# Late conditioning product of a hybrid HGRN2/pooling backbone: accumulated on VectorE instead of by one-column matmuls on TensorE

**Profiler page.** The page is one execution under the profiler, slowest core; times in us unless marked ns, Lnnn a source line. Parts: engine busy times, 40 slices in busy tenths (PEclk is TensorE's granted clock), DMA queues, the critical chain, the costliest instruction groups (busy, mean ns, idle before and its releaser), DMA issues.

```text
span 2283.8 us, 31581 instructions
## 1 busy us (share of the span) xinstructions
PE 2174.0 (95%) x12258; PEld 1580.2 (69%) x12258; DVE 1339.5 (59%) x2357; ACT 863.5 (38%) x1888; POOL 461.4 (20%) x439
## 2 busy tenths in 40 slices
PE   5799999999999999999999999999989999998998
PEld 2577777777777777777777777767766666665675
DVE  7747547638638638737727728755554546374444
ACT  5744344334434434424424424444432221314221
POOL 2021221222222222222222221000043223100110
PEclk7999999999999999999999999999999999999999
DMA  6210110110011010011011010253321111114443
GB/s 257 90 40 29 33 42 29 33 42 29 27 47 31 26 47 31 26 44 33 26 44 33 22 47 22 90 169 131 129 76 46 52 47 39 51 41 133 138 138 120
DMA packets 106757, 144.55 MB, mean 63 GB/s; under 512 B 7136, under 2 KB 74224, under 8 KB 105584
## 3 DMA queue, kind: packets, MB, share of 16 engines
q1 hardware_dynamic: 99648, 125.72, 16.9%
q10 hardware_dynamic: 6960, 16.80, 1.9%
HBM read 108.91 MB, written 33.57 MB: 62 GB/s over the span
## 4 chain that ended last, share of the span: by engine, by line
PE 85%; DVE 5%; ACT 5%; issue 3%; DMA 1%; SPq 0%; ACTq 0%; DVEq 0%
PE bank L1209 23%; PE bank L1210 22%; PE bank L1214 21%; PE bank L1340 3%; PE bank L1335 3%; PE bank L1355 3%; PE bank L1455 2%; PE bank L1366 2%; PE bank L1308 1%; PE bank L1319 1%; DVE xa L995 1%; DMA ada_sb<-in_ada_w 1%; ACT junk L362 1%; ACT hf L386 1%; ACT xa L664 1%
## 5 line engine op out<-in xcount | busy, mean ns | idle before, releaser
L1209 PE MATMUL bank<-h_hi,w_hi 128*128 128x512 f32 (+1 forms) x1472 | 567.0, 390 | 0.0
L1210 PE MATMUL bank<-h_hi,w_lo 128*128 128x512 f32 (+1 forms) x1472 | 548.2, 377 | 0.0
L1214 PE MATMUL bank<-h_lo,w_bf 128*128 128x512 bf16 (+1 forms) x1472 | 329.2, 366 | 0.0
L1209 PEld LDWEIGHTS bank<-h_hi,w_hi 128*128 128x128 f32 x1472 | 278.4, 189 | 46.7
L1210 PEld LDWEIGHTS bank<-h_hi,w_lo 128*128 128x128 f32 x1472 | 278.5, 189 | 45.4
L1214 PEld LDWEIGHTS bank<-h_lo,w_bf 128*128 128x128 bf16 x1472 | 129.2, 98 | 157.7 <-issue 41.9
L647 ACT ACTIVATE xa<-bank 128x512 f32<-128x512 f32 (+1 forms) x144 | 82.5, 573 | 366.3 <-PE bank L1214 366.3
L1209 PE MATMUL bank<-wo_hi,og_hi 128*128 128x512 f32 x512 | 207.2, 405 | 11.9 <-DVE wo_lo L1084 7.8
L1038 DVE SCALAR_TENSOR_TENSOR w_st<-w_st,cv,bank 128x128 f32<-128x128 f32 x560 | 193.5, 346 | 23.7
L1210 PE MATMUL bank<-wo_hi,og_lo 128*128 128x512 f32 x512 | 202.0, 395 | 0.0
L553 POOL TENSOR_TENSOR q<-qp,cv 128x512 f32<-128x512 f32 x64 | 77.6, 1213 | 580.3 <-PE bank L1340 329.3
(11 more groups left out here) (163 smaller groups left out, 3700.5 us busy)
## 6 DMA issues: line engine op xcount, KB each, us to landing
w_raw<-in_w_in SPq DMA_DIRECT2D x80, 256.0 KB, 2.9
ada<-in_ada_late SPq DMA_DIRECT2D x128, 128.0 KB, 2.1
ada_sb<-in_ada_w SPq DMA_DIRECT2D x8, 1024.0 KB, 11.9
xt<-in_x SPq DMA_DIRECT2D x16, 512.0 KB, 6.2
gated_scratch<-o_t ACTq DMA_DIRECT2D x32, 256.0 KB, 2.4
og<-gated_scratch SPq DMA_DIRECT2D x16, 512.0 KB, 4.0
xr<-in_x SPq DMA_DIRECT2D x16, 512.0 KB, 4.8
x_scratch<-xr ACTq DMA_DIRECT2D x16, 512.0 KB, 2.6
```

What stands on the lines that cost most here:

```text
L1209: pe.matmul(out_ap, hi, m_hi, start=start, stop=False)
L1210: pe.matmul(out_ap, lo, m_hi, start=False, stop=False)
L1214: return pe.matmul(out_ap, bf, m_lo, start=False, stop=stop)
```

**Timings so far.**

| | us |
|---|---|
| median of 3 runs | 2286.93 |
| lowest, highest | 2284.34, 2288.14 |
| the profiled execution | 2285.61 |
| its span | 2283.8 |
| TensorE matmul busy (PE) | 2174.0 (95%) |
| VectorE busy (DVE) | 1339.5 (59%) |
| ScalarE busy (ACT) | 863.5 (38%) |
| GpSimd busy (POOL) | 461.4 (20%) |
| late matmuls with `ada` as weights, x512, median of one | 0.25 |

**Reference program.**

```python
def _adaln(cond, w, b):
    mod = jax.nn.silu(cond) @ w + b
    return jnp.split(mod[:, None, :], 3, axis=-1)

def reference(x, c, ctx, c_ctx, ada_w, ada_b, ...):
    for i in range(DEPTH):                      # DEPTH = 2
        shift, scale, gate = _adaln(c, ada_w[i], ada_b[i])
        hx = rmsnorm(x, norm_w[i]) * (1.0 + scale) + shift
        if is_hgrn:
            s_f, s_b = hgrn2_final_states(hc, hgrn_w_in[j], lbs[j])
            x = x + gate * hgrn2_mixer(hx, hgrn_w_in[j], lbs[j], hgrn_gnorm_w[j], hgrn_w_out[j], s_f, s_b)
        else:
            x = x + gate * pool_mixer(hx, rows, GRID_W, pool_w_in[j], pool_w_grp[j], pool_scale[j], pool_w_out[j])
    return rmsnorm(x, final_norm_w)
```

**Patch.** The late conditioning is laid out the other way round: head h now computes 512 of the 4096 outputs (two halves of 256) over all eight blocks of 128 inputs. VectorE multiplies each 128x256 piece by a column of `silu(c)`, one scalar per partition, and adds it to the half's accumulator `lacc`. Two pieces are done per step in steps 1 to 9 (4 to 12 in the first head), one near the top of the step and one at its end. Once per half TensorE sums the accumulator over the partitions with two matmuls against a column of ones, at steps 8 and 12 (11 and 14 in the first head). The pieces have two buffers; to make room, the ring of weight halves has four slots instead of five, and each point of the schedule cuts a slice's own two halves. `late` is updated at step 16, and the final transpose of `late` is at step 17.

```diff
--- before.py
+++ after.py
@@ -55,7 +55,21 @@
 
 NLATE = 16
 LCOL = 4 * D // NLATE
-L0 = 2
+
+
+def late_index(st, first, top):
+
+    i = 2 * (st - (4 if first else 1)) - (1 if top else 0)
+    return i if 0 <= i < NLATE else None
+
+
+def late_sum_at(st, first):
+
+    return {11: 0, 14: 1}.get(st) if first else {8: 0, 12: 1}.get(st)
+
+
+LATE_ADD = 16
+LATE_OUT = 18
 
 
 def width(blk):
@@ -80,9 +94,9 @@
 
 
 
-CUTS = {0: [(0, 3), (0, 4)], 5: [(0, 5), (0, 6)], 9: [(0, 7), (0, 8)],
-        14: [(0, 9), (1, 0)], 19: [(1, 1), (1, 2)]}
-RING = 5
+CUTS = {0: [(0, 2), (0, 3)], 5: [(0, 4), (0, 5)], 9: [(0, 6), (0, 7)],
+        14: [(0, 8), (0, 9)], 19: [(1, 0), (1, 1)]}
+RING = 4
 
 
 def hybrid_kernel(nc, x, ctx, ada_w, ada_late, vecs, w_in, w_out, pool_w_in, pool_w_grp, pool_w_out,
@@ -135,6 +149,7 @@
         rstd = place("rstd", [P, 3, 18], FP32)
         late = place("late", [P, 4 * KT], FP32)
         reset = place("reset", [P, BLK], BF16)
+        one_col = place("one_col", [P, 1], FP32)
         held = cursor[0]
 
 
@@ -145,6 +160,10 @@
         w_lo = place("w_lo", [P, RING, 4, P], FP32R)
         w_bf = place("w_bf", [P, RING, 4, P], BF16)
         w_raw = place("w_raw", [P, 2, 4, P], FP32)
+        extra_at = cursor[0]
+        lacc = place("lacc", [P, 2, LCOL], FP32)
+        ada1_b = place("ada1_b", [P, LCOL], FP32)
+        cursor[0] = extra_at + 10 * P * 4
         v_tok = place("v_tok", [P, 18, P], FP32)
         kp_at = cursor[0]
         kp = place("kp", [P, 2, BLK], FP32)
@@ -166,9 +185,12 @@
         ge = place("ge", [P, NF, 9], FP32)
         cv = place("cv", [P, NF, 8], FP32)
         late_at = cursor[0]
-        ada1 = place("ada1", [P, LCOL], FP32)
+        ada1_a = place("ada1_a", [P, LCOL], FP32)
+        ada1 = (ada1_a, ada1_b)
+        late_end = cursor[0]
         cursor[0] = late_at
         grow = place("grow", [4 * KT, P], FP32)
+        assert cursor[0] <= late_end
         cursor[0] = kp_at
         v_t = place("v_t", [P, BLK], FP32)
 
@@ -264,13 +286,13 @@
                     hf_ready h_ready w_cut w_part proj_done proj_read v_tr v_ready clamped ln1p sg_ready f_ready
                     k_ready lf_ready scanned centred e1_ready e_ready gates_x small x_done kt_tr kt_ready a_done
                     a_masked u_done w_step q2_ready o_done o_read sq_ready o_tr rs_ln rs_ready og_mul og_ready
-                    late_mm late_sum late_tr late_row gate_out gate_in late_in ohi_ready olo_ready obf_ready
+                    late_acc late_mm late_sum late_tr late_row gate_out gate_in ohi_ready olo_ready obf_ready
                     obf0_ready yg_ready wo_cut wo_ready y_done x1_ready nrm_act xn_ready tr1_done hf1_ready
                     h1_ready pw_cut pw_part pl_chain p_ready y_mm y_read pclamped pln1p psg_ready gy_ready inv_in
                     fw_in zero_done fin_act head_vec c1_chain xn0 gy_mul0 h1_hi_ready cv_ready qp_ready h_mod""".split():
             s[n] = sem(n)
 
-        for n, slots in (("ada_in", KT), ("x_in", 8), ("raw_in", 2), ("og_out", NBLK), ("ot_in", 2), ("xr_in", 3),
+        for n, slots in (("ada_in", KT), ("late_in", 2), ("x_in", 8), ("raw_in", 2), ("og_out", NBLK), ("ot_in", 2), ("xr_in", 3),
                          ("x1_out", 3), ("praw_in", 2), ("wgrp_in", 2), ("gy_out", 2 * NBLK), ("wo_in", 4), ("out_done", 3)):
             for i in range(slots):
                 s[f"{n}{i}"] = sem(f"{n}{i}")
@@ -410,13 +432,12 @@
             load_half(0, 1)
             for t in range(2, 8):
                 load_x0(sp, t)
-            load_half(0, 2)
 
             def load_late(h, i):
 
-                need(sp, "late_mm", NLATE, h, i)
-                sp.dma_start(ada1[:, :], ada_late[bass.ds(h, 1), i, :, :].rearrange("a p n -> (a p) n")
-                             ).then_inc(s["late_in"], 16)
+                need(sp, "late_acc", NLATE, h, i - 1)
+                sp.dma_start(ada1[i % 2][:, :], ada_late[i % KT, bass.ds(h * 2 + i // KT, 1), :, :].rearrange("a p n -> (a p) n")
+                             ).then_inc(s[f"late_in{i % 2}"], 16)
 
             def head(h, first, last):
                 for st in range(NG):
@@ -426,8 +447,9 @@
                     if first and st == 0:
                         for t in range(8, NT0):
                             load_x0(sp, t)
-                    if L0 <= st + 1 < L0 + NLATE:
-                        load_late(h, st + 1 - L0)
+                    for i in (late_index(st, first, False), late_index(st + 1, first, True)):
+                        if i is not None:
+                            load_late(h, i)
             heads(sp, head)
 
 
@@ -518,7 +540,7 @@
             def cut_half(h, m):
 
                 need(pool, f"raw_in{m % 2}", 8 * NHALF, h, 16 * (m // 2 + 1))
-                b = m % RING
+                b = (NHALF * h + m) % RING
                 prev = m - RING
                 if prev >= 0:
                     need(pool, "proj_done", NG, h, LAST_OF[SLICES[prev // 2]] + 1)
@@ -532,7 +554,7 @@
                 pool.tensor_tensor(w_lo[:, b, :, :], raw, w_hi[:, b, :, :].bitcast(FP32),
                                    ALU.subtract).then_inc(s["w_cut"], 1)
 
-            for m in range(3):
+            for m in range(2):
                 cut_half(0, m)
 
             def head(h, first, last):
@@ -686,7 +708,7 @@
                         act.activation(k_tok[:, fi % 2, 0:n, :],
                                        bank[TB][:, 0:n * P].rearrange("p (a b) -> p a b", b=P),
                                        ACT.Copy).then_inc(s["kt_ready"], 1)
-                    if last and st == 20:
+                    if last and st == 21:
                         act.wait_ge(s["late_row"], 1)
                         act.dma_start(gate_d, grow[:, :]).then_inc(s["gate_out"], 16)
 
@@ -827,6 +849,7 @@
 
             step(dve.memset(eps[:, :], EPS))
             step(dve.memset(zero_col[:, :], 0.0))
+            step(dve.memset(one_col[:, :], 1.0))
             step(dve.memset(reset[:, :], 1.0))
             step(dve.memset(reset[:, 0:BLK:CHUNK], 0.0))
             dve.wait_ge(s["const_in"], 32)
@@ -913,13 +936,14 @@
                         split_first(st + 1)
                     if first and st == F0:
                         dve.wait_ge(s["zero_done"], 4)
-                    if st == L0 + NLATE:
-
-                        need(dve, "late_mm", NLATE, h, NLATE)
+                    late_piece(h, late_index(st, first, True))
+                    if st == LATE_ADD:
+
+                        need(dve, "late_mm", 2, h, 2)
                         need(dve, "late_sum", 1, h, 1)
-                        dve.tensor_tensor(late[:, :], late[:, :], bank[MB][:, 0:4 * KT], ALU.add
-                                          ).then_inc(s["late_sum"], 1)
-                    if last and st == L0 + NLATE + 1:
+                        cols = late[:, bass.ds(h * 4, 4)]
+                        dve.tensor_tensor(cols, cols, bank[MB][:, 0:4], ALU.add).then_inc(s["late_sum"], 1)
+                    if last and st == LATE_OUT:
                         dve.wait_ge(s["late_tr"], 1)
                         dve.tensor_copy(grow[:, :], bank[MB][0:4 * KT, 0:P]).then_inc(s["late_row"], 1)
                     if st == 0 and not first:
@@ -1050,6 +1074,22 @@
                                             ).then_inc(s["a_masked"], 1)
                     if st >= F0 + 11:
                         gate_out(h, st - (F0 + 11))
+                    late_piece(h, late_index(st, first, False))
+
+            def late_piece(h, i):
+
+                if i is None:
+                    return
+                k = i % KT
+                need(dve, f"late_in{i % 2}", 8 * NLATE, h, 16 * (i // 2 + 1))
+                if k == 0:
+                    need(dve, "late_mm", 2, h, i // KT - 1)
+                    dve.tensor_scalar(lacc[:, i // KT, :], ada1[i % 2][:, :], head_tab[:, k, 4:5], None, ALU.mult
+                                      ).then_inc(s["late_acc"], 1)
+                else:
+                    need(dve, "late_acc", NLATE, h, i)
+                    dve.scalar_tensor_tensor(lacc[:, i // KT, :], ada1[i % 2][:, :], head_tab[:, k, 4:5], lacc[:, i // KT, :],
+                                             ALU.mult, ALU.add).then_inc(s["late_acc"], 1)
 
             def normalise_out(h, bi):
 
@@ -1267,10 +1307,10 @@
                         if st + 1 < len(GT0):
                             transpose_first(st + 1, [k])
                         pe.wait_ge(s["hf_ready"], KT * st + k + 1)
-                    b = (2 * sl + k // 4) % RING
+                    b = (NHALF * h + 2 * sl + k // 4) % RING
                     wide_parts(pj, w_hi[:, b, k % 4, :], w_lo[:, b, k % 4, :], h_hi[:, k, col:col + w], k == 0)
                 for k in range(KT):
-                    b = (2 * sl + k // 4) % RING
+                    b = (NHALF * h + 2 * sl + k // 4) % RING
                     last = narrow_part(pj, w_bf[:, b, k % 4, :], h_lo[:, k, col:col + w], k == KT - 1)
```

(21 more changed lines are left out.)

**Predicted.** TensorE was taken to set the pace outside each head's middle, VectorE and ScalarE inside it. Per head 2.7 us plus nothing plus 0.7 us, less 0.2 us, gave 3.2 us, 26 us for 8 heads: 2262 us, between 2247 and 2274.

**Outcome.** The kernel now needs 1.1% less time.

| | before | after |
|---|---|---|
| median, us | 2287.13 (4 runs) | 2260.45 (4 runs, 2259.47 to 2261.66) |
| span of the profiled execution, us | 2283.8 | 2257.7 |
| mean granted TensorE clock | 0.976 | 0.978 |

The ratio is 0.9886, 95% interval 0.9868 to 0.9903: 26.7 us faster.

The account below looks back on a forecast made before the run.

Parts of the forecast that it names:

- Each late group is worth 0.34 us: Head loop outside the middle: each group of late matmuls closing a step takes 0.34 us on TensorE, 128 groups in all.
- steps 2 to 9: Each head's steps 2 to 9, where TensorE sets the pace: removing the late groups saves 8 x 0.34 = 2.7 us.
- The added sums are half as long as a late group, 0.2 us: TensorE gets 16 added groups of two matmuls, 0.2 us each; one per head lies outside the middle.
- Steps 10 to 14 give nothing, because VectorE and ScalarE set the pace there: Middle of each head: TensorE idles there, so savings ahead of its wait only lengthen it; gain nothing.
- VectorE's products cost nothing in the steps in which it is lightly loaded, 2 us in the first head: 128 products, 0.45 us each, 7 us per head, cost nothing; six pieces in first-head steps 9 to 12 may cost 2 us.
- Steps 15 to 17 give 0.7 us per head: End of the late matmuls' stretch: some 0.7 of 1.0 us saved per head, with VectorE at 8.4 of 10 us.
- The ring of four changes nothing: Weight-half ring: same waits on finished slices as the ring of five, late loads keep size and count; no change.
- The low clock spreads: Strongest way to be slower: longer idle and shifted VectorE work spread low clock, 5 us more per head, 2302 us; slower 0.04.

**Why the time came out as forecast, and which terms did not.**

The forecast was 2262 us and the kernel took 2260.45 us. The main cause is as stated: the one-column matmuls of the late conditioning stood in TensorE's stream in the steps in which TensorE sets the pace, and they are gone. With those matmuls alone left out of the old kernel it took 2249.04 us instead of 2287; with only those of steps 2 to 8 left out, 2257.55 us. But the sum reached the right total through terms that were off in both directions; that the two agree within 2 us is in part luck. "The middle" below is steps 10 to 14 of a head, where the forget gates and the recurrence pass between VectorE and ScalarE.

- *Each late group is worth 0.34 us.* Too small. The chain of waits shows 0.34 us for a group, because it counts from the modelled end of the matmuls before. The distance between the projection matmuls on either side shrank from 1.25 to 0.81 us and whole steps from 5.86 to 5.39 us: 0.44 to 0.47 us. Steps 2 to 7, all freed, gave 2.7 us per head, what had been forecast for steps 2 to 9.
- *The added sums are half as long as a late group, 0.2 us.* Wrong, by a misread count: the old kernel made two calls per step, recorded as four instructions, and a sum makes two calls as well. Step 8, which has a sum in place of a late group, kept its length (4.10 us). Outside the middle that costs 0.46 us per head. So steps 2 to 9 gave 7 x 0.46 = 3.2 us, against 2.7 - 0.2 = 2.5 us forecast.
- *Steps 10 to 14 give nothing, because VectorE and ScalarE set the pace there.* The mechanism held, and the place where it gives back was seen: with no late matmuls and no new work at all, steps 9 to 14 together shortened by 0.5 us, although six groups of 0.46 us had left them, and step 12 grew from 7.97 to 8.89 us. With only the matmuls of steps 2 to 8 left out, step 12 kept its 7.97 us. In the changed kernel steps 9 to 14 became 0.1 us longer (46.97 to 47.07 us), which includes the saving of step 9 and the price of the next point. TensorE's wait at step 14 is as long as it was (2.7 us); what was saved ahead of it returned at steps 12 and 13, where TensorE now waits for ScalarE's copy of the transposed keys (`k_tok`; 16.7 us in all, 2.2 before) and for VectorE's chain of state updates (8.0 us, 2.6 before).
- *VectorE's products cost nothing in the steps in which it is lightly loaded, 2 us in the first head.* The length of one was right (485 ns at the median against 450 estimated), but not the "nothing": the changed kernel without the products took 2244.24 us, so they cost up to 16.2 us. A part of that is not theirs, for in that run GpSimd's weight cuts fell earlier as well, which by the traces is worth up to 0.9 us per head. The last two products of a head stand at the end of step 8 and the top of step 9, ahead of the first operation of the gates, and GpSimd cuts weight halves at the same time; they take 0.83 and 1.32 us there and put off the gates. Leaving out these two of 16, with the cuts nearly where they were, gave 10 us back. VectorE's share of busy time in a light stretch (3.1 of 10 us) did not tell this. In the first head seven products, not six, fall into steps 9 to 12, and the run without products was 4.5 us shorter there and not 2.
- *Steps 15 to 17 give 0.7 us per head.* They gave 0.96 us (30.29 to 29.33 us). The busy share that the forecast went by, VectorE at 8.4 of 10 us, was read in steps 18 and 19; in steps 15 to 17 of the second head VectorE was busy for 24.9 of 30.3 us and TensorE for all of them.
- *The ring of four changes nothing.* On the waits for finished slices, yes, and the old kernel with the ring of four alone can't be told from the old kernel (0.9994, interval 0.9984 to 1.0004). The traces show 1.9 us gained at the start, where a third cut on GpSimd used to run beside VectorE's last preparation.
- *The low clock spreads.* Not in sum: 0.978 against 0.976 over the span, and 44 us of the head loop at the half clock (1.2 GHz) in both traces. But in the first head it reached one more step: at step 12 TensorE waits 3.2 us for `k_tok`, the clock falls at the end of that wait and stays at half for 6.8 us, and the step takes 14.0 us, 8.0 before. Elsewhere the low clock comes in steps 14 and 15, in some heads and not in others, and in the old kernel makes them 1.0 to 1.3 us longer where it stays for 6.8 us.

Per head, the second to the seventh lost 3.56 us on average, forecast 3.2. The terms taken one by one are 38.3 us for all matmuls gone, 16.2 us back for the products, 2.2 us for the ring (which is within the scatter) and 3.2 us back for the seven sums outside the middle, at 0.46 us each: 21.1 us. Measured are 26.7. The difference of 5.6 us is about what the early cuts in the run without products can explain, which make those look dearer than they are: step 12 is 8.05 us long there and 8.89 us in the old kernel without late matmuls, which has no products either, 0.84 us in each of seven heads or some 6 us. By this estimate the products cost about 10 us, which is what leaving out the last two of each head gave back. It is an estimate, for the two runs differ in more than the cuts; the first head's step 2, for one, is 1.3 us longer in both runs that left matmuls out of the old kernel. That GpSimd's cuts stretch the two products is read from their lengths and from the overlap in time; no run moved the cuts alone.

**What to carry to other kernels.**

What an instruction group costs in a full stream is read from the distance between its neighbours, with and without it, and not from its entry in the chain; and instruction records have to be matched against calls before a new group is priced by halves. Work moved to a less busy engine has to be placed by what stands behind it: here the two products at the border, just ahead of the first gate, cost 1.3 us per head in heads two to seven, the other 14 at most 0.4 us together. In a stretch where VectorE and ScalarE hand a recurrence to and fro, idle time between their operations was no room: there two products of 0.48 us lengthened the period from 6.76 to 7.60 us, and the kernel with all products in steps 9 to 17 took 2281.13 us. And when one variant shifts a third engine's work, as leaving out the products did with GpSimd's cuts, that shift has a price of its own and has to be compared against a run that doesn't have it.

**What the runs showed of the hardware beyond what was expected.**

An fp32 matmul with a 128x128 weight block and one moving column is recorded as two instructions, and a pair of such calls costs 0.44 to 0.47 us in a stream at full clock. VectorE's operations stretched while GpSimd was cutting weights: a 128x256 product from 0.48 to 0.83 and 1.32 us, the 128x512 product ahead of it from 0.69 to 1.58 us, a 128x8 operation on SBUF from 0.17 to 1.04 us, so that even a tiny operation can take about as long as one GpSimd operation (1.04 to 1.46 us). TensorE's wait of 2.7 us at step 14 went with 6.8 us at the half clock in six heads of the old kernel and with none in two.
